# A streaming encoder trunk on eight cores: three short chains re-cut (states, post norm, last projection)

## What was changed

States added in PSUM: chunk 0's factors now hold the decay over two chunks (cs_two), so that TensorE adds the states of chunks 0 and 1 in one place of PSUM; DVE copies that sum, multiplies it and adds chunk 2's state. The load of the second group's sums moves behind two steps of ACT.

The last down projection: every slab is taken alone, its two column halves in partitions 0 to 63 and 64 to 127 of one bank, so that each half of the partitions holds finished sums of other columns. The residual goes into the same places by plain matmuls with the identity. The squares of both halves are summed by one ACT instruction, and a matmul with a tile of two identities side by side (pairs) adds the two partitions that belong to a frame. The gains are loaded in that shape by two DMAs.

Post norm: DVE adds the squares of tiles 0 to 5 as they come (post_added), and TensorE sums that and tiles 6 and 7 in three matmuls where it had eight.

Not shown in the diff: the shapes of the tiles (rows, down, outw and junk have 128 partitions by 512, rcol and ss one column, pairs 128 by 128), the new semaphores, and LATE, which is gone.

```diff
     for n in range(U0, N_SLABS):
         if n == KV0 + RING + MORE:
             sp.wait_ge(k.slab_used, KV0)
-            sp.dma_start(k.rows[:, :], k.d_rows.to_broadcast([OUT, DM])).then_inc(k.rows_loaded, 16)
+            for half in range(2):
+                sp.dma_start(k.rows[OUT * half:OUT * half + OUT, :], k.d_rows[:, half * 512:half * 512 + 512].to_broadcast([OUT, 512])).then_inc(k.rows_loaded, 16)
         slab(n)
+    sp.wait_ge(k.final_done, 1)
     for half in range(2):
-        sp.wait_ge(k.final_done, half + 1)
         t = slice(half * 512, (half + 1) * 512)
-        sp.dma_start(k.d_out[:, t], k.down[:, half, :]).then_inc(k.stored, 16)
+        sp.dma_start(k.d_out[:, t], k.down[OUT * half:OUT * half + OUT, :]).then_inc(k.stored, 16)
     sp.wait_ge(k.stored, 32)


...
         pe.wait_ge(k.xtok_done, g * 4 + 4)
         pe.wait_ge(k.cbm_done, g + 1)
         for c in range(3):
-            out = ps[:, 4, c * 256:(c + 1) * 256] if c < 2 else ps[:, 3, 0:256]
-            last = pe.matmul(out, k.btok[:, c, :], k.xdd[:, c, :], start=True, stop=True)
+            half = slice(256, 512) if c == 2 else slice(0, 256)
+            last = pe.matmul(ps[:, 4, half], k.btok[:, c, :], k.xdd[:, c, :], start=(c != 1), stop=(c != 0))
         last.then_inc(k.state_ready, 1)

     def ssd_3(g):
...

     def post_squares(t, width):

-        for m in range(KT):
+        pe.wait_ge(k.post_added, 5 * t + 5)
+        pe.matmul(ps[:, 0, 256:256 + width], k.ones[:, :], k.sq[1][:, 0:width], start=True, stop=False)
+        for m in range(KT - 2, KT):
             pe.wait_ge(k.bsq_done, 16 * t + m + 1)
-            last = pe.matmul(ps[:, 0, 256:256 + width], k.ones[:, :], k.sqs[:, m, 0:width], start=(m == 0), stop=(m == KT - 1))
+            last = pe.matmul(ps[:, 0, 256:256 + width], k.ones[:, :], k.sqs[:, m, 0:width], start=False, stop=(m == KT - 1))
         last.then_inc(k.sq_summed, 1)

     def pre_squares(t, width):
...
         up_round(r)
         up_turn(r - 1)

-    def down_pair(p, ct):
-
-        for e in range(2):
-            last = pe.matmul(ps[OUT * e:OUT * e + OUT, 4 + ct, :], k.f1[:, 2 * p + e, 0:OUT], weights(D1 + 2 * p + e, ct, 512),
-                             start=(p == 0), stop=(p == FT // 2 - 1))
-            if ct:
-                last.then_inc(k.slab_used, 1)
-        return last
-
-    def pair_ready(p):
-        pe.wait_ge(k.f1_prod_done, p + 1)
-        slab_ready(D1 + 2 * p)
-        slab_ready(D1 + 2 * p + 1)
-
-    for p in range((FT - LATE) // 2):
-        if p == 2:
+    for kk in range(FT):
+        if kk == 4:
             up_turn(ROUNDS - 1)
             pe.wait_ge(k.rcol_done, 2)
             for c in range(KT):
-                last = pe.transpose(ps[0:OUT, 6 + c // 4, (c % 4) * P:(c % 4 + 1) * P], k.h1[:, c, 2:NQ], k.ident[:, :])
+                rows = slice(OUT * (c // 4), OUT * (c // 4) + OUT)
+                last = pe.matmul(ps[rows, 6, (c % 4) * P:(c % 4 + 1) * P], k.h1[:, c, 2:NQ], k.ident[:, :], start=True, stop=True)
             last.then_inc(k.residual_ready, 1)
-        pair_ready(p)
-        for ct in range(2):
-            down_pair(p, ct)
-
-    for ct in range(2):
-        for p in range((FT - LATE) // 2, FT // 2):
-            if ct == 0:
-                pair_ready(p)
-            last = down_pair(p, ct)
-        if ct == 0:
-            last.then_inc(k.down_ready, 1)
+        if kk % 2 == 0:
+            pe.wait_ge(k.f1_prod_done, kk // 2 + 1)
+        slab_ready(D1 + kk)
+        for half in range(2):
+            last = pe.matmul(ps[OUT * half:OUT * half + OUT, 4, :], k.f1[:, kk, 0:OUT], weights(D1 + kk, half, 512),
+                             start=(kk == 0), stop=(kk == FT - 1))
+        last.then_inc(k.slab_used, 1)
+    pe.wait_ge(k.pairs_set, 2)
+    pe.wait_ge(k.ss_done, 1)
+    pe.matmul(ps[:, 5, 0:1], k.pairs[:, :], k.ss[:, :], start=True, stop=True).then_inc(k.ss_added, 1)

...
         act.activation(k.dtr[:, :], k.dtl[:, :], ACT.Exp, scale=-1.0).then_inc(k.dt_exp, 1)

     def decay_sums():
-        act.wait_ge(k.cs_done, 4)
+        act.wait_ge(k.cs_done, 5)
         act.dma_start(k.d_cs, k.cs[:, :]).then_inc(k.cs_stored, 16)
         for c in range(4):
             t = slice(c * SC, (c + 1) * SC)
-            act.activation(k.dtw[:, t], k.cs[:, t], ACT.Exp, scale=-1.0, bias=k.cs[:, (c + 1) * SC - 1:(c + 1) * SC]).then_inc(k.dt_exp, 1)
+            bias = k.cs[:, (c + 1) * SC - 1:(c + 1) * SC] if c else k.cs_two[:, :]
+            act.activation(k.dtw[:, t], k.cs[:, t], ACT.Exp, scale=-1.0, bias=bias).then_inc(k.dt_exp, 1)

     def load_cs(g):
         if g >= 2:
...
             decay_sums()
             act.wait_ge(k.cs_stored, 16)
             load_cs(0)
-            load_cs(1)
             b_tokens(0)
             tap0(1, 0)
+            load_cs(1)
             tap0(1, 1)
             high(2, 0)
             exps(0)
...
         act.activation(k.cv1[q][:, 0:2, :, :], k.cv1[q][:, 0:2, :, :], ACT.Silu).then_inc(k.f1silu_done, 1)
     act.preload_act_table_set(EXP_SET)

-    def low_half(half):
-        if half == 0:
-            act.wait_ge(k.down_ready, 1)
-        else:
-            act.wait_ge(k.slab_used, U1 + FT)
-        act.activation(k.lowd[:, half, :], ps[OUT:2 * OUT, 4 + half, :], ACT.Copy).then_inc(k.lowd_done, 1)
-
-    def square(half):
-        act.wait_ge(k.down_done, half + 1)
-        act.activation(k.junk[:, half, :], k.down[:, half, :], ACT.Square, accum_out=k.ss[:, half:half + 1]).then_inc(k.ss_done, 1)
-
-    low_half(0)
-    square(0)
-    low_half(1)
-    square(1)
+    act.wait_ge(k.slab_used, U1 + FT)
+    act.activation(k.junk[:, :], ps[:, 4, :], ACT.Square, accum_out=k.ss[:, :]).then_inc(k.ss_done, 1)
     act.wait_ge(k.ss_added, 1)
-    rsqrt(k.rcol[:, 0:1], k.ss[:, 2:3]).then_inc(k.rcol_done, 1)
+    rsqrt(k.rcol[:, :], ps[:, 5, 0:1]).then_inc(k.rcol_done, 1)

...
             t = slice(c * SC, (c + 1) * SC)
             dve.tensor_tensor_scan(out=k.cs[:, t], data0=k.ones[0:NH, :], data1=k.dta[:, t], initial=0.0,
                                    op0=ALU.mult, op1=ALU.add).then_inc(k.cs_done, 1)
+        dve.wait_ge(k.cs_done, 4)
+        dve.tensor_tensor(k.cs_two[:, :], k.cs[:, SC - 1:SC], k.cs[:, 2 * SC - 1:2 * SC], ALU.add).then_inc(k.cs_done, 1)

     def dt_columns():
         dve.wait_ge(k.dt_exp, 7)
...
         dve.wait_ge(k.e_done, g * 3 + 3)
         if g:
             dve.wait_ge(k.yoff_ready, g)
-        for c in (1, 2):
-            w = k.dec[g % 2][:, :, c - 1:c].to_broadcast([P, HG, 64])
-            before = ps[:, 4, 0:256] if c == 1 else k.hst[:, 0, :]
-            own.link(dve.tensor_tensor(k.htmp[:, :].rearrange("p (h d) -> p h d", h=HG),
-                                       before.rearrange("p (h d) -> p h d", h=HG), w, ALU.mult))
-            added = ps[:, 4, 256:512] if c == 1 else ps[:, 3, 0:256]
-            ins = dve.tensor_tensor(k.hst[:, c - 1, :], k.htmp[:, :], added, ALU.add)
-            if c == 1:
-                own.link(ins)
-            else:
-                ins.then_inc(k.state_done, 1)
+        w = k.dec[g % 2][:, :, 1:2].to_broadcast([P, HG, 64])
+        own.done(dve.tensor_copy(k.hst[:, 0, :], ps[:, 4, 0:256]))
+        own.link(dve.tensor_tensor(k.htmp[:, :].rearrange("p (h d) -> p h d", h=HG),
+                                   ps[:, 4, 0:256].rearrange("p (h d) -> p h d", h=HG), w, ALU.mult))
+        dve.tensor_tensor(k.hst[:, 1, :], k.htmp[:, :], ps[:, 4, 256:512], ALU.add).then_inc(k.state_done, 1)

     def ssd_4(g):
         dve.wait_ge(k.ydiag_ready, g + 1)
...
         for m in range(KT):
             dve.wait_ge(k.low_copied, (LOW_ROUNDS + sum(1 for x in range(FT) if 2 * x in UP_HALVED) if t else 0) + m + 1)
             dve.tensor_tensor(k.mix[:, m, 0:width], ps[:, m, 0:width], k.sqs[:, m, 0:width], ALU.add).then_inc(k.mix_summed, 1)
+            if m >= 3:
+                dve.wait_ge(k.bsq_done, 16 * t + m - 1)
+                if m > 3:
+                    dve.wait_ge(k.post_added, 5 * t + m - 3)
+                before = k.sq[1][:, 0:width] if m > 3 else k.sqs[:, 0, 0:width]
+                dve.tensor_tensor(k.sq[1][:, 0:width], before, k.sqs[:, m - 2, 0:width], ALU.add).then_inc(k.post_added, 1)

     def boundary(t, w_post, off, h0, width):
         halved = t or OUT_HALVED < OUT_K
...
     f1_product(CT1 - 1)

     for half in range(2):
-        dve.wait_ge(k.lowd_done, half + 1)
-        dve.tensor_tensor(k.down[:, half, :], ps[0:OUT, 4 + half, :], k.lowd[:, half, :], ALU.add).then_inc(k.down_done, 1)
-        dve.wait_ge(k.down_done, half + 1)
-        if half == 0:
-            dve.wait_ge(k.rows_loaded, 16)
-        own.done(dve.tensor_tensor(k.outw[:, half, :], k.down[:, half, :], k.rows[:, half * 512:(half + 1) * 512], ALU.mult))
-    dve.wait_ge(k.ss_done, 2)
-    dve.tensor_tensor(k.ss[:, 2:3], k.ss[:, 0:1], k.ss[:, 1:2], ALU.add).then_inc(k.ss_added, 1)
```

(24 more changed lines are left out.)

## What the kernel has to compute

```python
def rmsnorm(x, w):
    return x * rsqrt(mean(x * x) + EPS) * w

# mixer: the states of the chunks, carried on with the chunks' decays
states = einsum(bm, exp(da_cs[last] - da_cs), xdt)        # one state per chunk
h_next = exp(da_cs[last]) * h + states                    # scan over the chunks
y_off  = einsum(cm, exp(da_cs), h)                        # what the carried state adds
h = h + rmsnorm(mixer(rmsnorm(h, a_pre)), a_post)

# feed-forward net, both layers
u = causal_dwconv(rmsnorm(h, f_pre) @ up)
h = h + rmsnorm((silu(gate) * val) @ down, f_post)
```

## Baseline

| | |
|---|---|
| median of the runs | 629.87 us |
| lowest run | 629.71 us |
| the profiled execution's own time | 628.49 us |
| its span, slowest core | 626.2 us on the page, 626.3 in the list of cores |
| spans of the eight cores | 624.0 to 626.3 us |
| TensorE busy | 97% of the span |
| VectorE, ScalarE, GpSimd busy | 67%, 54%, 2% |
| mean DMA rate | 194 GB/s |

### Its profile

The page is one execution under the profiler, slowest core; times in us unless marked ns, Lnnn a source line. Parts: engine busy times, 40 slices in busy tenths (PEclk is TensorE's granted clock), DMA queues, the critical chain, the costliest instruction groups (busy, mean ns, idle before and its releaser), DMA issues.

```text
span 626.2 us, 10571 instructions; the slowest of 8 cores (624.0 to 626.3 us)
## 1 busy us (share of the span) xinstructions
PE 604.7 (97%) x3963; PEld 508.8 (81%) x3963; DVE 417.8 (67%) x882; ACT 338.8 (54%) x706; POOL 11.6 (2%) x26
## 2 busy tenths in 40 slices
PE   7999799999999999999999999999999999999995
PEld 6798779897979798989999999999999988333341
DVE  4787868686868777575568899999656462134352
ACT  4674773738374755544666666668547251133341
POOL 0000000000000000000020000000003000000000
PEclk9999989999999999999999999999999999999998
DMA  8834343433335351589948576677870944899992
GB/s 240 297 142 132 108 128 97 141 105 131 108 129 129 107 182 54 140 253 335 355 162 261 182 246 219 209 241 246 259 230 18 272 132 141 276 285 329 343 323 68
DMA packets 37803, 121.43 MB, mean 194 GB/s; under 512 B 4408, under 2 KB 8698, under 8 KB 37754
## 3 DMA queue, kind: packets, MB, share of 16 engines
q1 hardware_dynamic: 33482, 116.50, 58.4%
q10 hardware_dynamic: 4272, 4.28, 2.7%
HBM read 120.43 MB, written 0.33 MB: 193 GB/s over the span
## 4 chain that ended last, share of the span: by engine, by line
PE 71%; DVE 15%; ACT 8%; issue 5%; DMA 1%; DVEq 0%; ACTq 0%; SPq 0%
PE ps L305 9%; PE ps L730 9%; PE ps L320 9%; PE ps L299 5%; PE ps L297 5%; PE ps L298 5%; PE ps L321 4%; DVE cv L1517 3%; DVE fwlo L275 3%; PE ps L561 3%; PE ps L754 3%; PE ps L669 2%; PE ps L597 2%; PE ps L590 2%; PE ps L408 1%
## 5 line engine op out<-in xcount | busy, mean ns | idle before, releaser
L297 PE MATMUL ps<-hs,whi 128*128 128x512 f32 x192 | 78.4, 408 | 0.0
L299 PE MATMUL ps<-hs,wlo 128*128 128x512 f32 x192 | 75.6, 394 | 0.0
L298 PE MATMUL ps<-hs,whi 128*128 128x512 f32 x192 | 75.4, 393 | 0.0
L320 PE MATMUL ps<-hs0h,fwhi 128*128 128x388 f32 x232 | 69.0, 366 | 0.6 <-DVE fwlo L275 0.6
L1245 DVE SCALAR_TENSOR_TENSOR cacc<-xbc,par,cacc 128x511 f32<-128x511 f32 (+3 forms) x96 | 63.8, 666 | 6.1 <-ACT cacc L865 3.8
L305 PE MATMUL ps<-hw,raw 128*128 128x194 f32 (+1 forms) x384 | 66.2, 328 | 0.0
L305 PEld LDWEIGHTS ps<-hw,raw 128*128 128x128 f32 x384 | 64.1, 189 | 0.6
L321 PE MATMUL ps<-hs0h,fwlo 128*128 128x194 f32 x232 | 58.5, 252 | 0.0
L275 DVE TENSOR_TENSOR fwlo<-more,fwhi 128x1024 fp32r<-128x1024 f32 x39 | 47.1, 1221 | 16.6 <-ACT fwhi L269 16.6
L320 PE MATMUL ps<-fh,fwhi 128*128 128x384 f32 x176 | 50.8, 361 | 0.8 <-DVE fwlo L275 0.5
L269 ACT ACTIVATE fwhi<-more 128x1024 fp32r<-128x1024 f32 x39 | 41.1, 1053 | 18.8 <-PE ps L321 18.8
(11 more groups left out here) (245 smaller groups left out, 1189.4 us busy)
## 6 DMA issues: line engine op xcount, KB each, us to landing
raw<-in_slabs SPq DMA_DIRECT2D x112, 512.0 KB, 6.3
more<-in_slabs SPq DMA_DIRECT2D x104, 512.0 KB, 7.2
csb<-cs_scratch ACTq DMA_DIRECT2D x8, 514.0 KB, 5.0
h<-in_x SPq DMA_DIRECT2D x8, 256.0 KB, 8.4
par<-in_par SPq DMA_DIRECT2D x1, 306.0 KB, 10.3
rows<-in_rows SPq DMA_DIRECT2D x1, 256.0 KB, 3.7
out<-down SPq DMA_DIRECT2D x2, 128.0 KB, 2.3
wdt<-in_wdt SPq DMA_DIRECT2D x1, 128.0 KB, 4.6
```

The lines of the kernel that those rows point to most:

```text
L297: pe.matmul(ps[:, bank, :], wh, k.hs[:, c, 0, :], start=(c == 0), stop=False)
L298: pe.matmul(ps[:, bank, :], wh, k.hs[:, c, 1, :], start=False, stop=False)
L299: return pe.matmul(ps[:, bank, :], wl, k.hs[:, c, 0, :], start=False, stop=(c == KT - 1))
L320: pe.matmul(ps[:, bank, 0:2 * width], k.fwhi[i][:, w], halves, start=start, stop=False, skip_group_check=True)
```

## Timing with the edit

The kernel now needs 0.71% less time.

The changed kernel takes 626.14 us at the median, the kernel before 629.78: a ratio of 0.9929, 95% interval 0.9915 to 0.9942, or 3.7 to 5.4 us. Measured again by five runs in turns with the kernel before, it took 624.88, ratio 0.9921 (0.9908 to 0.9935), 4.1 to 5.8 us. Runs in which the cores of one die were disturbed count in the medians but not in the ratios: 626.14 is the slowest of the three undisturbed runs, the fastest of which took 624.55. The forecast was 626.0, or 3.9 us less. The profiled execution took 625.93; its slowest core, whose rows stand here unless another core is named, has a span of 623.9.

A forecast was written before the change was run, and what follows sets the result against it. TensorE, busy nearly the whole span, was taken as the bound. States 2.85, both boundaries 0.45 and the last down projection 0.6 net sum to 3.9 us less: 626.0 us, range 623.8 to 629.0.

The forecast's parts named there:

- States: Mixer, DVE's hst chain ahead of L408: 0.58 us shorter a group, five groups gain 2.85 us, lower bound 2.3.
- The rival of another wait in the middle groups: Mixer: another wait replaces the removed one, only first and last groups gain, 1.15 instead of 2.85, 627.7 us; chance 0.14.
- Boundary 1: First post norm boundary: fewer TensorE instructions bring the logarithm 0.3 to 0.4 us earlier; 0.3 taken.
- The rival of linked adds: Post norm: DVE's adds run linked, 0.39 apart, logarithm 0.6 late; both boundaries +1.2 instead of -0.45, 627.6 us; chance 0.14.
- Boundary 2: Second post norm boundary: gain of 0.15 us, as POOL memsets run beside DVE's additions; other end a 0.3 loss.
- Residual: Last down projection: eight transpositions become eight full matmuls of two instructions, costing 0.87 us more on TensorE.
- the lower of its two ends: Residual of the last down projection: extra cost of 0 if the halves overlap; the other end is 0.95.
- The four-fold rival: Residual: each matmul costs four transpositions, 3.5 us in all, +2.6 instead of +0.87, 627.7 us; chance 0.03.
- Tail: From TensorE's end to the span's end: 7.12 us becomes 5.64, a gain of 1.48.
- Halves apart: Last down projection: the two halves don't run side by side, 18.7 us more, 644.7 us; chance 0.02.
- The clock: Post norm boundaries: TensorE's clock falls after standing 1.2 us, costing 1.7; one fall 627.7 us, two 629.4; chance 0.06.

The follow-up runs named there:

- one_half: The changed kernel with both column halves of the last down projection written to partitions 0 to 63, leaving out the upper half's result; 642.91 us.
- adds_linked: The changed kernel with DVE's sums of mix and adds of squares behind the third each waiting for the one before; 628.35 us.
- best_timed: The changed kernel with residual matmuls alternating between halves, TensorE taking tile 5 before DVE's sum, second output half stored from ACT's queue; 623.83 us, ratio 0.9903.

## Looking back

### Why the prediction was right, and where a step missed

The time (626.0 against 626.14) and the mechanism of each part hold; the terms, by the table:

- **States**: 2.85 forecast, 2.37 + 0.60 = 2.97 measured. Copy to multiply is 0.34 (0.33 forecast), 1.26 to the weight load as forecast, and five groups gain 0.56 to 0.60 each. The rival of another wait in the middle groups is out.
- **Boundary 1**: 0.3 forecast, 0.31 measured, with the sums 0.58 apart as before. The rival of linked adds was priced at 0.6 late for each; linked by hand they are 0.66 late at the first, and at the second 0.69 where the clock holds.
- **Boundary 2**: "so there I take 0.15" was too little: 0.30. The memsets don't stretch these additions the way one of POOL's adds stretched another. The row taken as nearest was of another POOL operation, while the trace before had DVE's sums beside the same memsets, at 0.36.
- **Residual**: "They come in order of halves, so hardly any run side by side: +0.87" is the term most off: +0.49. In that order too a half passes three instructions of the other, so only the first 0.49 us run alone; in turns they cost nothing, the lower of its two ends. The four-fold rival is out: sixteen instructions in 1.02 us are two for each of eight, of the length of the transpositions'. The ratio in the Trainium skill's "TensorE: Matmul & The Clock Gate", Terms, would have put 32 such lengths there; the runs don't agree with it here.
- **Tail**: 1.48 forecast, 1.34 measured. The one-column matmul takes 0.54 from the sum's end (618.72) to the logarithm (619.26), not 0.45, and first issue to end is 3.3, not 3.05; the other steps were shorter by some 0.2 in all.
- **Halves apart**: the rival did not occur, as the calls stayed 0.218 apart. Its price of 18.7 was right (18.5 in one_half).
- **The clock**: no fall at the boundaries, where TensorE stands 1.08 us. The rival was not idle, though: with a stand of 2.07 (adds_linked) seven cores of eight fell behind the second boundary. The fall at 80 to 84 stays as it was, on other cores.

The misses add up: forecast 3.9, by stretches 4.4. The largest, the residual, is 0.38 of it. That forecast and median nevertheless agree within 0.2 us owes something to the scatter: the second comparison's median is 1.1 below the forecast, and the profiled execution, forecast at 624.6, took 625.93. The prediction also took 2% for what a measurement can tell from no change; the interval of the ratio ends at 0.9942, well short of 1.

### What to carry to other kernels

Where an engine is busy 97% of the span, price an edit by what ends last at each place, and add up stretches inside the span; a single run of eight cores, 1 us apart from the next, can't weigh terms of 0.3. Two operations on VectorE pay only their spacing when the second doesn't wait for the first (0.34 against 0.45 here), so put the link one operation further back, and see that the round fits the pace of the engine that feeds it. Mind also TensorE, which stands while it waits for the last add: behind a stand of 2.07 us its clock fell on seven cores at one boundary and on none at the other, behind 1.08 on none. Calls on different halves of the array ran side by side in turns and two by two; in a run of four calls and four (eight instructions each) the first 0.49 us ran alone, over half of the 0.87 that the sixteen instructions need side by side.

### What was not expected

- The clock's fall at 80 to 84 us strikes each core by itself, in two to six of eight, costs 1.6 us there, and follows two waits of 0.97 and 0.85 us on TensorE. Core 0 of the changed kernel has the same two waits without the fall (its L408 to L408 is 25.01), so the waits alone don't decide it; with 0.31 and 0.18 in their place it wasn't seen, in one trace.
- From the first boundary's logarithm to the second projection's end some cores take 162.9 instead of 162.1 (two in the first trace after the change, five in best_timed's), with a granted clock of 1.00. Its cause is open.
- With linked adds TensorE's clock fell behind the second boundary on seven of eight cores, and behind the first on none, after stands of the same length. What decides between the two is open.
- A matmul of one half of the array started ahead of three of the other half that were queued before it, on every core.
- POOL's memset left DVE's two-input addition at 0.35 us, where POOL's adds stretch one to 0.57.
